# Weight matrices of a mixer and mixture-of-experts layer packed by partition on the host, with gate and up weights loaded in halves of rows

### Which function is being tuned?

```python
def reference(x, p, ...):                       # x (2, 8192, 1024) float32
    x = layer_norm(x, ln_in_g, ln_in_b)
    h = x @ w_in + b_in                         # w_in 1024 x 2560
    a_val, a_gate, b_gate, c_gate, v = split(h) # 512 columns each
    a = a_val * sigmoid(a_gate)
    a = silu(layer_norm(causal_depthwise_conv(a, conf_dw_w, conf_dw_b)))   # 31 taps
    s = b_gate * causal_depthwise_conv(c_gate * v, sc_w, sc_b)             # 3 taps
    x = layer_norm(ALPHA * x + concat([a, s]) @ w_out + b_out)             # w_out 1024 x 1024
    # top-1 of 4 expert groups, then top-2 of its 4 experts; combine = their weights
    hg, hu = x @ w_gate[e], x @ w_up[e]         # each of 16 experts: 1024 x 256
    r = ALPHA * x + sum_e((silu(hg) * hu * combine[e]) @ w_down[e])        # 256 x 1024
    gate = sigmoid(r @ w_pg + b_pg)             # 1024 x 1024
    return layer_norm(r + gate * (p @ w_pp))    # w_pp 256 x 1024
```

### What was edited?

The host lays every weight matrix out so that a partition's share of a load is one contiguous run in device memory. w_gate and w_up become one tensor w_gu; its two loads take the upper and the lower half of the rows of both, where the loads before took all rows of one of them. Number, order and bytes of the loads are as before, and so are the tiles in SBUF and all that reads them.

```diff
--- before.py
+++ after.py
@@ -101,15 +101,14 @@
     ps = dt_in("ps", [NT, DPLE])
     pp = dt_in("pp", [128, PP_N])
     rows = dt_in("rows", [1, 8704])
-    w_in = dt_in("w_in", [D, DIN])
-    w_out = dt_in("w_out", [D, D])
+    w_in = dt_in("w_in", [128, 8 * DIN])
+    w_out = dt_in("w_out", [128, 8 * D])
     w_r = dt_in("w_r", [D, 20])
     b_r = dt_in("b_r", [1, 20])
-    w_gate = dt_in("w_gate", [NE, D, DE])
-    w_up = dt_in("w_up", [NE, D, DE])
-    w_down = dt_in("w_down", [NE, DE, D])
-    w_pg = dt_in("w_pg", [D, D])
-    w_pp = dt_in("w_pp", [DPLE, D])
+    w_gu = dt_in("w_gu", [NE, 128, 16 * DE])
+    w_down = dt_in("w_down", [NE, 128, 2 * D])
+    w_pg = dt_in("w_pg", [128, 8 * D])
+    w_pp = dt_in("w_pp", [128, 2 * D])
     ident = dt_in("ident", [128, 128])
     tri = dt_in("tri", [128, 128])
     cst = dt_in("cst", [128, 149])
@@ -122,10 +121,9 @@
     g_dram = nc.dram_tensor("g_spill", [512, 4, 520], BF16).ap()
     flags_dram = nc.dram_tensor("flags_spill", [1, 16], I32).ap()
 
-    w_in_v = w_in.rearrange("(dc p) f -> p dc f", p=128)
-    w_out_v = w_out.rearrange("(dc p) f -> p dc f", p=128)
-    w_pg_v = w_pg.rearrange("(dc p) f -> p dc f", p=128)
-    w_pp_v = w_pp.rearrange("(dc p) f -> p dc f", p=128)
+    w_out_v = w_out.rearrange("p (dc f) -> p dc f", dc=8)
+    w_pg_v = w_pg.rearrange("p (dc f) -> p dc f", dc=8)
+    w_pp_v = w_pp.rearrange("p (kc f) -> p kc f", kc=2)
     w_r_v = w_r.rearrange("(dc p) f -> p dc f", p=128)
 
     with contextlib.ExitStack() as st:
@@ -308,16 +306,18 @@
             area = Area(nc, base, base + n * 12288)
             wslot += [(area("wgu%d" % i, [128, 8, 512], BF16), area("wd%d" % i, [128, 2, D], BF16)) for i in range(i0, i0 + n)]
 
+        gu_half = lambda e_, h: w_gu[e_, :, 8 * DE * h:8 * DE * h + 8 * DE].rearrange("p (dc f) -> p dc f", dc=4)
+
         def load_expert(eng, e_, part):
             wgu, wd = wslot[e_ % 12]
             if part == 0:
-                eng.dma_start(out=wgu[:, :, 0:256], in_=w_gate[e_].rearrange("(dc p) f -> p dc f", p=128)).then_inc(
+                eng.dma_start(out=wgu[:, 0:4, :], in_=gu_half(e_, 0)).then_inc(
                     sm("w_exp%d" % (e_ % 12)), 16)
             elif part == 1:
-                eng.dma_start(out=wgu[:, :, 256:512], in_=w_up[e_].rearrange("(dc p) f -> p dc f", p=128)).then_inc(
+                eng.dma_start(out=wgu[:, 4:8, :], in_=gu_half(e_, 1)).then_inc(
                     sm("w_exp%d" % (e_ % 12)), 16)
             else:
-                eng.dma_start(out=wd[:], in_=w_down[e_].rearrange("(fc p) d -> p fc d", p=128)).then_inc(
+                eng.dma_start(out=wd[:], in_=w_down[e_].rearrange("p (fc d) -> p fc d", fc=2)).then_inc(
                     sm("w_exp%d" % (e_ % 12)), 16)
 
         def mixer_sync(eng):
@@ -941,7 +941,7 @@
                     full("pj", b_ // 8, b_ % 8, nproj(b_ % 8) - 1)
                     if b_ < 8:
                         full("halo", b_)
-                eng.dma_start(out=wslab[s % 3][:, :, 0:ncol], in_=w_in_v[:, :, c0:c0 + ncol]).then_inc(
+                eng.dma_start(out=wslab[s % 3][:, :, 0:ncol], in_=w_in[:, 8 * c0:8 * (c0 + ncol)].rearrange("p (dc f) -> p dc f", dc=8)).then_inc(
                     sm("w_in%d" % (s % 3)), 16)
 
             load_slab(0)
@@ -1678,10 +1678,17 @@
     cst = np.concatenate([np.broadcast_to(np.arange(128, dtype=np.float32)[None, :], (128, 128)),
                           512.0 * (sub // 4) + sub % 4 + 4.0 * lane + 1.0, NT + 1.0 + lane,
                           np.broadcast_to(np.array([[4.0, 3.0, 2.0, 1.0]], np.float32), (128, 4))], axis=1)
+    rows_p = lambda w: w.reshape(w.shape[0] // 128, 128, w.shape[1]).transpose(1, 0, 2)
+    flat = lambda w: np.ascontiguousarray(w.reshape(128, -1))
+    cuts = [256 * s for s in range(4)] + [1024 + 384 * s for s in range(5)]
+    w_in_q = np.concatenate([flat(rows_p(w_in_p)[:, :, a:b]) for a, b in zip(cuts[:-1], cuts[1:])], axis=1)
+    gu = np.concatenate([f(inp["w_gate"])[0], f(inp["w_up"])[0]], axis=2)
+    w_gu = np.stack([flat(rows_p(gu[e])) for e in range(NE)])
+    w_dn = np.stack([flat(rows_p(f(inp["w_down"])[0][e])) for e in range(NE)])
     shared = {
-        "rows": np.ascontiguousarray(rows), "w_in": w_in_p, "w_out": f(inp["w_out"])[0], "w_r": w_r,
-        "b_r": np.ascontiguousarray(b_r), "w_gate": f(inp["w_gate"])[0], "w_up": f(inp["w_up"])[0],
-        "w_down": f(inp["w_down"])[0], "w_pg": f(inp["w_pg"])[0], "w_pp": f(inp["w_pp"])[0],
+        "rows": np.ascontiguousarray(rows), "w_in": np.ascontiguousarray(w_in_q), "w_out": flat(rows_p(f(inp["w_out"])[0])), "w_r": w_r,
+        "b_r": np.ascontiguousarray(b_r), "w_gu": w_gu, "w_down": w_dn,
+        "w_pg": flat(rows_p(f(inp["w_pg"])[0])), "w_pp": flat(rows_p(f(inp["w_pp"])[0])),
         "ident": np.eye(128, dtype=np.float32),
         "tri": np.triu(np.ones((128, 128), np.float32), k=1),
         "wrow": wrow.reshape(128, 576), "mask": np.tile(np.eye(32, dtype=np.float32), (4, 1)),
```

### What does the profiler show before the change?

The page is one execution under the profiler, slowest core; times in us unless marked ns, Lnnn a source line. Parts: engine busy times, 40 slices in busy tenths (PEclk is TensorE's granted clock), DMA queues, the critical chain, the costliest instruction groups (busy, mean ns, idle before and its releaser), DMA issues.

```text
span 885.9 us, 12831 instructions; the slowest of 8 cores (868.2 to 885.9 us)
## 1 busy us (share of the span) xinstructions
PE 634.9 (72%) x3836; PEld 351.1 (40%) x3836; DVE 500.6 (57%) x1056; ACT 311.0 (35%) x413; POOL 134.5 (15%) x152
## 2 busy tenths in 40 slices
PE   0656478897998589858886288588486886897840
PEld 0322354355645275346656244244233443343310
DVE  3524386677577854758586522132112235799998
ACT  3896033014502253102322033133222433685430
POOL 2010001000010011105000056136231310000000
PEclk9977689997999779969795689699688897898975
DMA  7779738976996469958999289979999213815413
GB/s 168 151 101 160 151 48 186 160 129 135 198 159 87 91 135 188 151 78 141 202 179 177 46 142 204 192 142 177 266 227 198 78 48 110 309 47 207 152 72 142
DMA packets 117863, 131.49 MB, mean 148 GB/s; under 512 B 24054, under 2 KB 92150, under 8 KB 117786
## 3 DMA queue, kind: packets, MB, share of 16 engines
q0 software_dynamic: 81632, 67.65, 50.7%
q1 hardware_dynamic: 36154, 62.90, 26.0%
HBM read 150.67 MB, written 38.04 MB: 213 GB/s over the span
## 4 chain that ended last, share of the span: by engine, by line
PE 36%; DMA 22%; DVE 21%; issue 12%; ACT 5%; SPq 2%; DVEq 1%; ACTq 0%; POOL 0%; POOLq 0%
PE pb L1028 6%; PE pb L429 5%; DMA xg<-xh_spill,idx 5%; DMA y_spill<-yb,idx 5%; DMA G<-g_spill 4%; DMA g_spill<-gl 3%; PE pb L489 3%; ACT wt L537 3%; PE pb L1052 3%; PE pb L1514 3%; DMA res<-xs 2%; DVE tc L671 2%; PE pb L476 2%; DVE yr L1604 2%; PE pb L1475 2%
## 5 line engine op out<-in xcount | busy, mean ns | idle before, releaser
L429 PE MATMUL pb<-xnT,wslab 128*128 128x512 bf16 x640 | 158.9, 407 | 24.3 <-DVE gl L721 19.9
L429 PEld LDWEIGHTS pb<-xnT,wslab 128*128 128x128 bf16 x640 | 64.1, 103 | 106.3 <-issue 47.2
L1028 PE MATMUL pb<-wgu,xT 128*128 128x512 bf16 x384 | 97.5, 400 | 10.2 <-DVE scr L1278 7.6
L1246 DVE SCALAR_TENSOR_TENSOR hid<-sg,wts,pb 128x256 bf16<-128x256 f32 x48 | 23.0, 480 | 110.2 <-ACT sg L1179 92.5
L944 POOL DMA_DIRECT2D wslab<-w_in x32 | 28.7, 899 | 317.5 <-PE pb L429 143.0
L1514 PE MATMUL pb<-wob,rT 128*128 128x512 bf16 x256 | 66.3, 406 | 4.2 <-ACT rT L1538 4.2
L476 PE MATMUL pb<-wt,G 128*128 128x128 bf16 x576 | 38.4, 235 | 32.9 <-DMA G<-g_spill 32.7
L1028 PEld LDWEIGHTS pb<-wgu,xT 128*128 128x128 bf16 x384 | 38.5, 102 | 59.1 <-issue 20.5
L537 ACT ACTIVATE wt<-wk,mask 128x576 bf16<-128x576 f32 x20 | 51.8, 2964 | 8.2 <-DMA mask<-mask 8.0
L583 ACT ACTIVATE sv<-pb,pps 128x512 f32<-128x512 f32 x16 | 11.0, 687 | 120.3 <-PE pb L429 120.3
L1052 PE MATMUL pb<-wd,hT 128*128 128x512 bf16 x192 | 52.1, 400 | 0.3
(11 more groups left out here) (238 smaller groups left out, 1143.0 us busy)
## 6 DMA issues: line engine op xcount, KB each, us to landing
wslab<-w_in POOLq DMA_DIRECT2D x16, 768.0 KB, 16.4
wslab<-w_in POOLq DMA_DIRECT2D x16, 512.0 KB, 7.5
xt<-xs SPq DMA_DIRECT2D x16, 512.0 KB, 9.7
res<-xs SPq DMA_DIRECT2D x16, 512.0 KB, 12.8
x_spill<-res SPq DMA_DIRECT2D x16, 512.0 KB, 10.1
wgu<-w_gate POOLq DMA_DIRECT2D x16, 512.0 KB, 26.2
wgu<-w_up POOLq DMA_DIRECT2D x16, 512.0 KB, 28.8
wd<-w_down POOLq DMA_DIRECT2D x16, 512.0 KB, 29.1
```

Of the source, the lines that this page charges most:

```text
L429: i_ = eng.matmul(b[:, :], ws[:, dc, c * 128:(c + 1) * 128], xnT[tt % 2][:, dc, :], start=dc == 0, stop=dc == 7)
L1028: i_ = eng.matmul(banks[1 + u % 2][:, :], xT[(u // 2) % 2][:, dc, :], wslot[e_ % 12][0][:, dc, :], start=dc == 0, stop=dc == 7)
L1246: eng.scalar_tensor_tensor(hid[u % 2][:], sg[u % 2][:], wts[:, i, e_ % 4:e_ % 4 + 1], banks[1 + u % 2][:, 256:512], ALU.mult, ALU.mult).th ...
```

### What were the times without the change?

| what | value |
|---|---|
| time, median of 3 runs | 893.08 us (891.51 to 893.09) |
| profiled execution: its own time | 887.47 us |
| span of its slowest core (core 4) | 885.9 us |
| spans of all cores | 868.2 to 885.9 us |
| PE busy | 634.9 us, 72% of the span |
| DVE busy | 500.6 us, 57% |
| ACT busy | 311.0 us, 35% |
| POOL busy | 134.5 us, 15% |
| bytes moved by DMA | 131.49 MB, mean 148 GB/s |
| packets | 117863, of which 24054 under 512 B and 92150 under 2 KB |
| chain that ended last | PE 36%, DMA 22%, DVE 21%, issue 12%, ACT 5% |

### What was predicted before the run?

The prediction took TensorE and, behind it, transfers sharing queue 0 with the weight loads as the bound. It took back 13 us of TensorE's idle time and 8 us of the G wait, 21 us, for 872 us, from 850 to 894.

### Did it help?

Run time went up by 1.3%.

The changed kernel took 903.52 us, the median of 4 runs (902.66 to 904.04), beside 892.3 us for the kernel before: a ratio of 1.0131, 95% interval 1.0105 to 1.0156. The kernel became slower, by less than 2% but clear of the interval. In all that follows a median holds every execution of a run, while the ratios leave out the executions in which one die was disturbed. The profiled execution took 903.59 us; its slowest core is core 3, no longer core 4.

A forecast was written before the change was run, and what follows sets the result against it.

The forecast's parts named there:

- Where a packet's time was taken from: Queues 0 and 1: 829 B packets take 88 ns, 1740 B packets 102 ns, so time grows much less than size.
- a quarter off queue 0's engine time: Queue 0, whole span: about 34,700 packets instead of 81632, same bytes, estimated to lose a quarter of its engine time.
- The gain among the experts: Between 555 and 580 and 618 and 690 us: a third of TensorE's 38 us idle comes back, 13 us.
- TensorE's waits for gathers: Gathers share queue 0 with the weight loads and end late; TensorE waits 26.7 us for them.
- The G wait: G's round trip on queue 1: of TensorE's 32.7 us wait, a quarter comes back, 8 us.
- the turns of long and short packets: Rival: long queue 0 packets delay queue 1's G packets, a few us per round trip, about 902 us; slower 0.13.
- no matmul waits for a weight tile: Where the change acts: no matmul waits for a weight tile itself; gathers, scatters and G's round trip end late.

### Why was the prediction wrong?

The prediction was 872 us, faster than the 893.08 us before; the change made the kernel 1.3% slower, 903.52 us.

**The main cause.** Most of the weight loads that run during the mixer and just behind it, the wide slabs and the expert loads, now come in packets of 6144 and 4096 B written. They share the 16 DMA engines with queue 1, whose stores of convolution inputs (256 B packets) and residual loads and stores (2 to 4 KB) VectorE waits for. In most of the counted stretches the engines gave both queues about as many packets, 46 to 46 in 2 us, and queue 1 three for one at most; so its share of the time fell as the other's packets grew. In the mean of the cores VectorE's wait for the stores of convolution inputs rose from 0.3 to 20.1 us and its wait for the residual loads from 3.8 to 27.8 us. With the loads up to the first gather read in short runs, and long runs kept for gate and up of the later experts and for the last stage's weights, these waits were 0.3 and 4.9 us and the kernel took 884.91 us, 1.1% less than before (0.9886, 0.981 to 0.9961), instead of 1.3% more. That these packets' length costs the time is shown by these runs; that the engine's turns are the way it does so is read from the counts, and no run moved the stores to another queue.

**Where a packet's time was taken from (wrong in size).** The prediction read 88 ns for an average of 829 B on queue 0 and 102 ns for 1740 B on queue 1, concluded that a packet's time grows much less than its size, and took a quarter off queue 0's engine time. But queue 0's weight loads read float32 and write bfloat16, so they read twice the bytes counted here: a plain packet of 4096 B took 160 ns, a converting one of 4096 B written 322 ns. In the packet records the median time of a converting load is 60 ns for 512 B written, 79 ns for 768, 173 ns for 2048, 322 ns for 4096 and 474 ns for 6144, or some 23 ns a packet and the rest by bytes. At that, 46976 packets fewer (34656 after 81632) on 16 engines would save an estimated 68 us of the 449; a quarter would have been 112 us. Queue 0's engine time fell by 50 us, to 399 us, 11%. The sizes should have been taken one by one, within one queue.

**The gain among the experts (right in kind, mis-sized).** It was put at 13 us. From the first to the last gate and up matmul the mean of the cores fell by 5.9 us, from 203.3 to 197.4 us; where only gate and up of the later experts and the last stage's weights had long runs it was 7.6 us shorter than with every load in short runs (199.8 against 207.4 us, on one chip). In all eight profiles it is 197.1 to 199.8 us with the later expert loads long and 203.3 to 208.0 us with them short. These loads share queue 0 itself with the gathers and scatters. The prediction pointed to TensorE's waits for gathers, which did not move (25.0 us in the mean of the cores before, 24.4 after); shorter became the waits for scatters to land, 56.9 us before and 45.8 after.

**The G wait (shorter, but not for the reason given).** On the slowest core it fell from 32.7 to 19.7 us, more than the 8 us forecast, and this is no hit. Three of the stores that fill g_spill took 27 to 33 us there, and VectorE waited 41.4 us for them, after 0.6 us; G was asked for later. On the one core without that wait for stores G cost 29.5 us, and with the wide slabs in short runs again 32.4 to 37.8 us.

**The step that failed.** The prediction treated all of the mixer's transfers as gaining from a lighter queue 0: a quarter of the wait for G, 8 us, was to come back. In its place, long packets on queue 0 took the engines from the small transfers of queue 1. The two waits of G's round trip, VectorE's for its stores and TensorE's for its loads, rose together from 32.9 to 43.9 us in the mean of the cores, and the wait for the residual loads, which the sum did not hold, rose by 24 us. The prediction named the turns of long and short packets as the strongest way to the other side, with 902 us, and gave 13% for slower; it let the sum of engine time decide over the question of who waits for which transfer. The slabs are fetched ahead, and TensorE waited for one once, 4.3 us on core 4 (the prediction says that no matmul waits for a weight tile); the stores beside them were wanted at once. That the 902 us of this rival came near the 903.52 us measured is partly luck: it counted on a few us in each of the four round trips of G, while the largest loss stands behind them, beside the residuals.

**How the loss is made up.** In the stretch from the last convolution matmul to the first gate and up matmul, the loads of experts 2 to 6 stand in queue 0; it grew by 13.7 us (109.4 to 123.1), stayed at 122.3 us with only the w_in slabs cut, and was 109.9 us with these expert loads cut too. In the chain of core 3 a store of x and a load of the residual take 38.4 us there, where the chain of the same core before has no transfer among its longest pieces. The runs do not part gate and up from w_down in this. Against it stands the gain among the experts. The w_in slabs add 0.5 to 1.1% to the time in the changed kernel (1.0131 and 1.0138 with long slabs, 1.0082 and 1.0024 with cut ones). With w_in alone packed, no loss could be measured (1.0009, 0.9963 to 1.0055), although VectorE's waits for the stores were there. Why the slabs cost time only together with the long expert loads is open.

**Not the layout.** With w_in and the gate and up weights in the new layout, but read in the short runs of before (and the other weights laid out as before), the kernel took 893.47 us, ratio 1.0001 (0.996 to 1.0041).

### What carries over to other kernels?

Longer runs made a load cheaper here, but they also gave its queue a larger share of the DMA engines; that paid where the transfers behind it stood in the same queue, and cost where another queue's shorter packets were wanted at once. Before packing a prefetched weight, look for whoever waits on a transfer of another queue in the same stretch, and try short runs for the prefetch there. A time per packet or per byte is to be read size by size and within one queue, with the bytes read beside the bytes written.

### What did the runs show of the hardware?

- A load that converts float32 to bfloat16 took 60 ns for a packet of 512 B written and 322 ns for 4096 B (medians among the experts): eight packets of 512 B cost 480 ns, so the long one saves a third. A plain packet of 4096 B took 160 ns, half of the converting one.
- While both queues were busy, long packets took longer than that: 6144 B packets 593 to 697 ns in the counted stretches, beside a median of 474 ns over the mixer. What lengthens them was not tried.
- Packets of 6144 B written stand in the records as one, and queue 1 got one to three packets for each of them in the counted stretches, not the same bytes.
